# Pooling mixer: channels mixed ahead of the sliding sums, with rows of h as stationary operand

**Profile.** The page is one execution under the profiler, slowest core; times in us unless marked ns, Lnnn a source line. Parts: engine busy times, 40 slices in busy tenths (PEclk is TensorE's granted clock), DMA queues, the critical chain, the costliest instruction groups (busy, mean ns, idle before and its releaser), DMA issues. The chain is left out here.

```text
span 2256.1 us, 39033 instructions
## 1 busy us (share of the span) xinstructions
PE 2099.5 (93%) x15458; PEld 1923.2 (85%) x15458; DVE 1379.4 (61%) x2119; ACT 1047.9 (46%) x1579; POOL 1085.8 (48%) x683
## 2 busy tenths in 40 slices
PE   5999999779989799999999999787999999999997
PEld 4886579445569799999999999786999999999997
DVE  1524788877641575555656658657755556566595
ACT  3313667746542555555443333256554555333334
POOL 4110011328745445554576657423544555766673
PEclk8998999879999899999999999898999999999998
DMA  8554465500022444444643444103444446433441
GB/s 293 167 162 119 141 204 189 180 27 1 1 96 83 140 134 157 148 135 142 226 172 116 153 172 160 61 3 112 157 139 153 154 138 219 172 127 139 159 169 77
DMA packets 236370, 309.99 MB, mean 137 GB/s; under 512 B 19821, under 2 KB 174685, under 8 KB 228245
## 3 DMA queue, kind: packets, MB, share of 16 engines
q1 hardware_dynamic: 229533, 293.07, 38.1%
q10 hardware_dynamic: 4160, 8.65, 1.0%
q0 software_dynamic: 2496, 5.77, 0.9%
HBM read 225.06 MB, written 80.84 MB: 136 GB/s over the span
## 5 line engine op out<-in xcount | busy, mean ns | idle before, releaser
L2474 PE MATMUL pair<-ohi,rhi 128*128 128x264 f32 x1808 | 519.7, 287 | 25.9 <-DVE olo L2631 12.9
L2474 PE MATMUL pair<-ohi,rlo 128*128 128x264 f32 x1808 | 517.2, 286 | 0.0
L2474 PE MATMUL pair<-olo,rhi 128*128 128x264 f32 x1808 | 516.4, 286 | 0.0
L2474 PE MATMUL pair<-ohi,dhi 128*128 128x264 f32 x1792 | 509.5, 284 | 0.0
L2474 PE MATMUL pair<-ohi,dlo 128*128 128x264 f32 x1792 | 508.8, 284 | 0.0
L2474 PE MATMUL pair<-olo,dhi 128*128 128x264 f32 x1792 | 507.9, 283 | 0.0
L2442 POOL TENSOR_TENSOR rlo<-r,rhi 128x512 fp32r<-128x512 f32 x218 | 343.4, 1608 | 341.8 <-DVE r L2587 277.3
L2474 PEld LDWEIGHTS pair<-ohi,rhi 128*128 128x128 f32 x1808 | 343.7, 190 | 29.2 <-issue 26.1
L2451 POOL TENSOR_TENSOR dlo<-raw_a,dhi 128x512 fp32r<-128x512 f32 x160 | 296.4, 1885 | 106.9 <-ACT dhi L2346 106.9
L2474 PEld LDWEIGHTS pair<-ohi,rlo 128*128 128x128 f32 x1808 | 344.2, 190 | 0.0
L2474 PEld LDWEIGHTS pair<-olo,rhi 128*128 128x128 f32 x1808 | 344.0, 190 | 0.0
(11 more groups left out here) (346 smaller groups left out, 3605.5 us busy)
## 6 DMA issues: line engine op xcount, KB each, us to landing
hid_spill<-sp SPq DMA_DIRECT2D x224, 264.0 KB, 2.4
o<-hid_spill SPq DMA_DIRECT2D x56, 1056.0 KB, 4.9
r<-in_w_up_dram SPq DMA_DIRECT2D x128, 256.0 KB, 3.4
raw_a<-in_w_down_dram SPq DMA_DIRECT2D x32, 1024.0 KB, 7.3
mraw_i<-in_w_mod_dram SPq DMA_DIRECT2D x20, 1024.0 KB, 6.4
mraw_q<-in_w_mod_dram SPq DMA_DIRECT2D x12, 1024.0 KB, 5.1
x_spill<-x SPq DMA_DIRECT2D x16, 528.0 KB, 7.0
mraw<-in_w_mod_dram SPq DMA_DIRECT2D x8, 1024.0 KB, 9.4
```

What stands on the lines that cost most here:

```text
L2474: last = pe.matmul(out[:, q, 0:HQ], w[:, k, c], b[:, k, q * HQ:(q + 1) * HQ], start=(fresh and k == 0 and w is w_hi and b is b_hi), stop=( ...
```

**Starting point.**

| | us |
|---|---|
| median of 3 executions (lowest, highest) | 2257.78 (2256.93, 2260.12) |
| the profiled execution's own time | 2258.04 |
| its span in the profile | 2256.1 |
| PE busy | 2099.5 (93%) |
| DVE busy | 1379.4 (61%) |
| ACT busy | 1047.9 (46%) |
| POOL busy | 1085.8 (48%) |

**Computes.**

```python
def pool_mixer(h, prev, pos0, w_grp, scale):
    n, t, d = h.shape
    ext = jnp.concatenate([prev.astype(h.dtype), h], axis=1)
    cs = jnp.pad(jnp.cumsum(ext.astype(jnp.float32), axis=1), ((0, 0), (1, 0), (0, 0)))
    P = POOL_STATE                                      # 15
    end = cs[:, P + 1:P + 1 + t]
    pos = pos0 + jnp.arange(t)
    parts = []
    for g, w in enumerate(POOL_WINDOWS):                # 2, 4, 8, 16
        lo, hi = g * POOL_GROUP_DIM, (g + 1) * POOL_GROUP_DIM       # 256 channels each
        win = end[..., lo:hi] - cs[:, P + 1 - w:P + 1 - w + t, lo:hi]
        cnt = jnp.minimum(w, pos + 1).astype(jnp.float32)[None, :, None]
        parts.append(win / cnt - h[..., lo:hi].astype(jnp.float32))
    pooled = jnp.stack(parts, axis=2)
    out = jnp.einsum('ntgc,gcd->ntgd', pooled, w_grp.astype(jnp.float32)).reshape(n, t, d)
    out = out * scale.astype(jnp.float32)
    return out.astype(h.dtype), ext[:, -P:]

# in the layer, with adaLN shift, scale and gate:
h = modulate(rmsnorm(x, norm_mix_g[i]), sh1, sc1)
m, st = pool_mixer(h, prev, pos0, pool_w[j], pool_scale[j])
x = x + g1[:, None, :] * m
```

**Modification.** Mixing the channels and summing over rows are done in the other order. ACT and DVE split h itself into hhi and hlo, straight from the scaled x; `mixed(g)` takes 128 rows of h (128 channels by 128 rows) as the stationary operand and the 256 columns of the group's weights as the moving one, so that its result has rows on partitions, and ACT copies it out (mrows). `windows(d)` applies the band matrix to mrows, and DVE adds the whole 1024 columns to x in one instruction. The 64 transposes of h and the copies to hrow are gone. The sample rows keep their order (sums, then mixing), with 48 products of their own (`sample_mixed`). The last 15 prompt rows of h and the sample rows of h, which leave the kernel as new state, are kept in `ends`. The split of the mixing weights by ACT moves to the head of its block, and the first weight loads of the next MLP block wait for the lower parts of h and the sample sums in place of the last band product. The diff without its memory layout and semaphore names:

```diff
...
@@ -2898,8 +2901,10 @@
         def pooled_in(d):
             return wide(3 if d % 2 == 0 else 1)
 
-        def mixed_in(d, c):
-            return bank(4 + (3 * d + c) % 2)
+        MIX_BANKS = (0, 1, 5)
+
+        def mix_bank(n):
+            return bank(MIX_BANKS[n % 3])
 
         with nc.Block() as block:
             @block.sync
@@ -2914,52 +2919,67 @@
                 sp.wait_ge(pool_st, 16 * (NB + 1))
                 sp.wait_ge(out_st, 32)
                 sp.wait_ge(hf_ready, KT8)
-                sp.wait_ge(band_mm, KT8)
+                sp.wait_ge(rows_lo, KT8)
+                sp.wait_ge(sband_mm, 1)
                 load_first(sp, 1)
 
             @block.scalar
             def _(act):
-                def rows_in(d):
-
-                    act.wait_ge(hd_t, d + 1)
-                    if d >= 2:
-                        act.wait_ge(band_mm, d - 1)
-                    act.activation(hrow[:, d % 2, :], wide(0), ACT.Copy).then_inc(hd_in, 1)
-
                 def upper(d):
-                    act.wait_ge(band_mm, d + 1)
-                    act.activation(hhi[:, d, 0:SEQ], pooled_in(d), ACT.Copy).then_inc(pooled_hi, 1)
-
+                    bias = mod[:, 1, d:d + 1, 0]
+                    act.wait_ge(t_ready, 25 + d + 1)
+                    act.activation(hhi[:, d, 0:SEQ], tt2[:, d % 2, :], ACT.Identity, bias=bias).then_inc(rows_hi, 1)
+                    act.activation(ends[:, d, 0:PS], tt2[:, d % 2, SEQ - PS:SEQ], ACT.Identity,
+                                   bias=bias).then_inc(hf_ready, 1)
+
+                def mixed_copy(n):
+                    act.wait_ge(mixed_mm, n + 1)
+                    act.activation(mrows[:, n // 4, 2 * (n % 4):2 * (n % 4) + 2, :],
+                                   mix_bank(n).rearrange("p (r c) -> p r c", r=2), ACT.Copy).then_inc(mixed_in, 1)
+
+                def squares(d):
+                    act.wait_ge(down_empty, G_POOL + d + 1)
+                    for c in range(NC):
+                        square(act, 3, d, c)
+
+                for a in range(2):
+                    u = U_POOL + a
+                    split_unit_hi(act, u, u % 2, raw_count(u), (down_ready, G_POOL))
                 norm_root(act, 2)
                 act.wait_ge(root_mm, 3 * (TILES + 1))
                 act.activation(root_sb[:], wide(3), ACT.Copy).then_inc(root_copied, 1)
-                for s in range(KT8 + 5):
-                    if s < KT8:
-                        act.wait_ge(t_ready, 25 + s + 1)
-                        act.activation(hf[:, s, 0:SEQ], tt2[:, s % 2, :], ACT.Identity,
-                                       bias=mod[:, 1, s:s + 1, 0]).then_inc(hf_ready, 1)
-                    if s == 1:
-                        act.wait_ge(hs_t, 1)
-                        act.wait_ge(hs_zero, 1)
-                        act.activation(hrow_s[0:NS, :], wide(1)[0:NS, :], ACT.Copy).then_inc(hs_in, 1)
-                    if s in (2, 3):
-                        u = U_POOL + s - 2
-                        split_unit_hi(act, u, u % 2, raw_count(u), (down_ready, G_POOL))
-                    if s == 3:
-                        act.wait_ge(sband_mm, 1)
-                        act.activation(hhi[:, :, SEQ:ROWS], bank(4)[:, 0:KT8 * NS].rearrange("p (k c) -> p k c", k=KT8),
-                                       ACT.Copy).then_inc(spooled_hi, 1)
-                    if 1 <= s <= KT8:
-                        rows_in(s - 1)
-                    if 2 <= s < KT8 + 2:
-                        upper(s - 2)
-                    if s == KT8 + 2:
-                        act.wait_ge(pstate_t, 1)
-                        act.activation(hrow_p[:], wide(0)[0:PS, :], ACT.Copy).then_inc(pstate_done, 1)
-                    if s >= 5:
-                        for c in range(NC):
-                            act.wait_ge(down_empty, G_POOL + 3 * (s - 5) + c + 1)
-                            square(act, 3, s - 5, c)
+                for g in range(2):
+                    upper(2 * g)
+                    if g:
+                        for n in range(2):
+                            mixed_copy(n)
+                    upper(2 * g + 1)
+                for n in range(2, 4):
+                    mixed_copy(n)
+                act.wait_ge(hs_t, 1)
+                act.wait_ge(hs_zero, 1)
+                act.activation(hrow_s[0:NS, :], wide(1)[0:NS, :], ACT.Copy).then_inc(hs_in, 1)
+                upper(4)
+                for n in range(4, 8):
+                    mixed_copy(n)
+                act.wait_ge(sband_mm, 1)
+                act.activation(hhi[:, :, SEQ:ROWS], bank(4)[:, 0:KT8 * NS].rearrange("p (k c) -> p k c", k=KT8),
+                               ACT.Copy).then_inc(spooled_hi, 1)
+                for d in range(5, KT8):
+                    upper(d)
+                squares(0)
+                for g in range(2, NG):
+                    for n in range(4 * g, 4 * g + 2):
+                        mixed_copy(n)
+                    squares(2 * g - 3)
+                    for n in range(4 * g + 2, 4 * g + 4):
+                        mixed_copy(n)
+                    squares(2 * g - 2)
+                squares(5)
+                act.wait_ge(pstate_t, 1)
+                act.activation(hrow_p[:], wide(0)[0:PS, :], ACT.Copy).then_inc(pstate_done, 1)
+                for d in range(6, KT8):
+                    squares(d)
 
             @block.gpsimd
             def _(pool):
@@ -2971,31 +2991,49 @@
 
             @block.tensor
             def _(pe):
-                def rows_of(d):
-
-                    pe.wait_ge(hf_ready, d + 1)
-                    if d >= 1:
-                        pe.wait_ge(hd_in, d)
-                    for i in range(TILES):
-                        ins = pe.transpose(wide(0)[:, i * P:(i + 1) * P], hf[:, d, i * P:(i + 1) * P], ident)
-                    ins.then_inc(hd_t, 1)
+                def weights(g):
+                    slot = (U_POOL + g // 2) % 2
+                    first = (g % 2) * 2 * 256
+                    return [[w[:, slot, first + 256 * k:first + 256 * k + 256] for k in range(2)] for w in (whi, wlo)]
+
+                def mixed(g):
+                    hi, lo = weights(g)
+                    pe.wait_ge(hi_ready, U_POOL + g // 2 + 1)
+                    pe.wait_ge(lo_ready, U_POOL + g // 2 + 1)
+                    pe.wait_ge(rows_hi, 2 * g + 2)
+                    pe.wait_ge(rows_lo, 2 * g + 2)
+                    for n in range(4 * g, 4 * g + 4):
+                        if n == 2:
+                            pe.wait_ge(hs_ready, 1)
+                        if n >= 3:
+                            pe.wait_ge(mixed_in, n - 2)
+                        for r in range(2):
+                            o = mix_bank(n)[:, r * 256:(r + 1) * 256]
+                            rows = slice((2 * (n % 4) + r) * P, (2 * (n % 4) + r + 1) * P)
+                            for k in range(2):
+                                a, b = hhi[:, 2 * g + k, rows], hlo[:, 2 * g + k, rows]
+                                pe.matmul(o, a, hi[k], start=k == 0, stop=False)
+                                pe.matmul(o, a, lo[k], start=False, stop=False)
+                                ins = pe.matmul(o, b, hi[k], start=False, stop=k == 1)
+                        ins.then_inc(mixed_mm, 1)
 
                 def windows(d):
 
-                    pe.wait_ge(hd_in, d + 1)
                     if d == 0:
                         pe.wait_ge(band_in, 16)
                         pe.wait_ge(root_copied, 1)
                     elif d == 1:
                         pe.wait_ge(hs_in, 1)
                     else:
-                        pe.wait_ge(pooled_hi, d - 1)
-                        pe.wait_ge(vlo, 24 + d - 1)
+                        pe.wait_ge(down_empty, G_POOL + d - 1)
                     o = pooled_in(d)
+                    g, m = divmod(d, 2)
                     for i in range(TILES):
-                        first = (B_0 if i == 0 else B_G) + BW * (d // 2)
+                        if m == 0 and i % 2 == 0:
+                            pe.wait_ge(mixed_in, 4 * g + i // 2 + 1)
+                        first = (B_0 if i == 0 else B_G) + BW * g
                         n = BW if i % 4 < 3 else P
-                        h = hrow[:, d % 2, i * P:(i + 1) * P]
+                        h = mrows[:, g, i, m * P:(m + 1) * P]
                         ins = pe.matmul(o[:, i * P:i * P + n], h, band[:, first:first + n], start=(i == 0),
                                         stop=(i % 4 == 3), skip_group_check=True)
                         if i == 3:
@@ -3016,85 +3054,98 @@
                                         stop=True)
                     ins.then_inc(sband_mm, 1)
 
-                def mixed(d):
-                    a = d // 4
-                    u = U_POOL + a
-                    if d % 4 == 0:
-                        pe.wait_ge(hi_ready, u + 1)
-                        pe.wait_ge(lo_ready, u + 1)
-                    if d % 2 == 0:
```

(127 more changed lines are left out.)

**After the run.** The edit hardly moved the run time (+0.22%).

The changed kernel takes 2263.2 us (median of 12 executions; 2259.25 for 12 of the kernel before beside them), a ratio of 1.0022 with a 95% interval of 1.0014 to 1.003. That is 4 us slower by the medians and 5 us by the ratio, where 9 us faster was forecast.

The account below looks back on a forecast made before the run. PE was taken to bound the stage: about 47 us of work from 1472.5, 3.5 for low clock, 2.5 of waits, 4 of tail, ending near 1530, 9 us earlier than before. Forecast 2249 us, range 2242 to 2256.

Parts of the forecast that it names:

- the longer head: Start of the stage: PE needs two scaled tiles and lower parts; weights' split ahead of ACT's square root costs some 1.5 us.
- That PE sets the end, and that its stretch shrinks: Whole stage: the end waits for PE, which idles little; 64 transposes go, about 7 us, leaving about 47 us at full clock.
- a low clock at the start: PE's first products of the stage: the clock will be low again, as at 0.67 before, costing about 3.5 us.
- the term of the samples: Sample rows on PE: 48 added small products, 4 us; samples and small transposes besides them, another 4 us.
- That PE starts later: PE's first work in the stage: starts near 1472.5 us and not at 1468, waiting for two scaled tiles and lower parts.
- The tail was taken as 4 us: Behind the last band product near 1526: residual of 1024 columns, squares and sums, about 4 us, last norm group near 1530.
- The strongest other side that was named: First two groups' 96 products at half clock, samples' chain holds up the rest: some 15 us more, 2264 us; slower had 0.06.

**Why the prediction was wrong.**

**The main cause.** The kernel became slower because the split of the mixing weights was moved to the head of the stage, into the norm chain that everything there waits for. It put 4.76 us on the path: 1.5 us because ACT's split (2.00 us) stood ahead of the square root, and 3.3 us because GpSimd's part of the split ran beside VectorE's chain and held up two instructions of nine elements for 1.36 and 2.27 us in place of 0.17. With GpSimd's split put behind the chain the ratio fell from 1.0022 to 1.0008, and with both splits behind it to 0.9998 (0.9988 to 1.0008): the loss is gone, with all of the new mixing left in. That the kernel is then level, and not 9 us faster, is due to the products of the samples and to the tail, below. The second of these steps is not clear of the noise, and the stage was as long in both traces (80.81 and 80.74 us); ACT's 1.5 us are shown in the length of the chain alone. The step of the prediction that failed here is the longer head: it had 1.5 us for the square root behind ACT's split, and put GpSimd's part of the split at nothing, without a reason. The Trainium skill has the rule, in SBUF — State Buffer, Who interferes with whom: a VectorE instruction with two inputs in SBUF contends with a GpSimd instruction that reads SBUF, and the ports that they share are locked by one of the two at a time, so that the order of issue decides which one waits. The traces agree: the two held instructions ended at 1463.91 and 1466.22, and GpSimd's two at 1463.89 and 1466.19.

**That PE sets the end, and that its stretch shrinks**, was right in its result: the stretch fell from 67.67 to 57.99 us. The reason given did not hold: it was that PE idles little there, and that its work shrinks because 64 transposes go (7 us at full clock). In the kernel before PE waited for 7.7 us of the 67.67, and after for none, and those waits are most of the 9.7 us. PE's busy time fell by only 1.95 us, because new products took the place of the transposes and the granted clock over the stretch was lower (0.87 in the mean against 0.92). The step sized the stretch at 53.5 us, with the mixing unchanged, 4 us for 48 small products of the samples, 2.5 us of waits and 3.5 us for a low clock at the start. The groups of mixing took 5.8 us each at full clock, nearly as sized (22.5 us for the four). What failed is the term of the samples. The 48 products took 7.12 us, and would have taken some 5.3 at the 0.11 us apart of their first two thirds. The clock, which was 1.00 before the samples, was 0.50 in parts of the 14 us that followed, so that two tiles of band products took 3.67 and 3.79 us in place of 2.05; the forecast had no term for that. The sample sums and the transposes for the state took 5.2 us where 4 were put down. That the whole came out only 4.5 us too long is in part luck: no wait came, and the low clock at the start cost 2.2 us.

In the kernel before, the mixing of the samples had no products of its own: they were 32 of the last chunk's 352 columns, an estimated 0.7 us in all (48 products that start 0.16 us apart). With the head undone and the 48 products cut to one, which leaves out most of the samples' mixing, the kernel took 2249.94 us, a ratio of 0.996 (0.9947 to 0.9973) against 0.9998 with them: 0.4%, or 8.6 us, of which the two traces show 6.6 in the stage. That this is the forecast time is a coincidence: the samples' mixing that the forecast counted is mostly left out there, and the tail is as long as in the changed kernel (8.4 us).

**That PE starts later**, for two tiles and their lower parts, was right: from the end of the norm chain to PE's first work it took 2.65 us more, forecast at 2.9.

**The tail was taken as 4 us** from the last band product to the last norm products; to the next norm it was 8.35 us, where the kernel before had 4.34 from its last mixing product. Before, the last tile's residual came in chunks, and most of its squares were summed while PE still worked. Now a whole tile goes through residual, squares and additions behind the last product, and the sums of two earlier tiles still stand in GpSimd's queue: with those cut to 16 of 352 columns the tail was 1.0 us shorter. Most of the norm products then run at a low clock, 0.22 us each for 0.13: from the end of GpSimd's last addition to the next norm it took 2.62 us, against 1.43 before, which is 1.2 us more. By difference, some 1.8 us of the 4.0 are left for the last tile's own residual, squares and additions; no run tested that part by itself.

**The sum.** Against the forecast the head cost 3.3 us more, PE's stretch 4.5 and the tail 3 (the forecast ends at the start of the last norm products, 1.4 us ahead of the next norm in the kernel before), which turns 9 us of gain into the 1.74 us of loss that the stage shows. The timed loss is 5 us by the ratio. The two traces put 1.7 of it into the stage and 1.2 into what follows; what is left is no more than the start of the stage moves from run to run, and was not traced to a cause. The strongest other side that was named, 2264 us, is near the measured time by luck. It had the first two groups' products all at half clock, and a wait for the samples' copies and splits: the first group took 7.98 us against 5.8, the second ran at full clock (5.78 us), and PE did not wait at all. It did not have the head.

**What to carry to other kernels.**

Work that is moved into a stretch where an engine seems idle must be checked against what runs beside it: a long GpSimd instruction that reads SBUF can stop VectorE's shortest instructions (2.27 us for 0.17 here), and those may be a norm's chain with everything behind it. Before a gain is put down to work that goes, take the busy time and the waits of the stretch apart: here it was mostly waits that went. Columns that ride along in wide products cost little (an estimated 0.7 us here); taken out as products of their own they took 7 us, and the clock fell among them as well. When the last stage of a pipeline gets faster, look at whether the reduction behind it (here the squares on GpSimd, 2.7 us a tile against 2.1) still keeps up.

**What the runs showed of the hardware that was not expected.**

- Two VectorE instructions of nine elements took 1.36 and 2.27 us beside GpSimd's splits, and 0.17 us each as soon as these came later.
- With PE busy without a gap, the granted clock still fell from 1.00 to 0.50 around runs of products of 32 columns (behind 16 sums, 3.49 us, and among 48 mixings, 7.12 us). It fell among the 48 in all four traces that have them. Behind the 16 it fell in the kernel before too, but not in the trace with the squares' sums cut short, where the next tile ran at 1.00. With few wide products in the place of both, it stayed at 1.00 up to a wait of 2.14 us.
- Products of 32 columns came 0.11 us apart at full clock and 0.21 at half, those of 256 columns 0.12 us apart at full clock.
- The stretches of low clock differ from run to run in work that is the same: PE's work took 57.99 us in one trace of it and 59.32 and 61.29 in two others whose changes lay elsewhere in the stage.
